# VectorE's order in two SwiGLU output stages: a panel's remainders and sums ahead of the finished pair's output sums

## The chip, the cores and the metric

The kernel runs on one core of a Trainium2 chip, in one launch. The metric is the device time of a run in microseconds (us), lower is better. About 0.5% of it is what a measurement of this kernel can tell from no change.

## What is computed

Two stacks of transformer blocks over one sequence of 512 tokens and width 1024: first two layers (layer 0 with sparse attention, layer 1 with a recurrent mixer), each followed by a SwiGLU block, then one more layer of another kind. What matters here is the SwiGLU of the two layers:

```python
def _swiglu(h, w_in, w_out):
    gate, up = jnp.split(h @ w_in, 2, axis=-1)
    return (jax.nn.silu(gate) * up) @ w_out
# for each layer: x = x + _swiglu(_rmsnorm(x, norm2[i]), w_ffn_in[i], w_ffn_out[i])
```

The hidden width is 2816 = 22 x 128, and `w_out` is 2816 x 1024. All inputs are f32.

## The kernel before

**Two-part numbers.** Every f32 matrix that TensorE multiplies is split into a high half in f16 and a low half (the remainder) in bf16, and a product is three matmuls: high x high, high x low, low x high. For weights the split is done in the kernel, panel by panel: a panel is loaded into one of three slots of `wring`, ScalarE casts it into `w_hi` (L1879), VectorE writes the remainder into `w_lo` (L2478). `w_hi` and `w_lo` have three buffers (units).

**The output stage.** The product with `w_out` saves matmuls by a scheme of Strassen's kind: output tiles and hidden tiles are taken in pairs, and seven products of 256 columns stand for eight. The 8 output tiles of 128 features make four pairs, n = 0 to 3. Each pair sums over 11 hidden tiles, in three panels of 4, 4 and 3 tiles (panels 0, 1 and 2 of the pair). Of each panel, seven combinations of weights are needed. Three are the loaded blocks ("plain"); four come from sums. So a panel has three splits, in this order, on both engines:

- plain: ScalarE casts three blocks (128x1536), VectorE takes the remainder;
- first: VectorE makes sums in `wring` (L2471, then L2474 and L2476), ScalarE casts two blocks (128x1024), VectorE takes the remainder;
- second: the same for the other two blocks.

For a panel of three tiles the widths are 1152 and 768. The function `split_to(m)` of an engine carries on that engine's splits up to number m; both engines go through the splits in the same order. `split_next(pairs, pr, i)` names the last split of the panel after panel i: in pair n, i = 0 stands for panel 1, i = 1 for panel 2, and i = 2 for panel 0 of pair n + 1, or for the first panels of the next stage behind pair 3 (and, in layer 1, behind pair 1).

**When a weight buffer comes free.** A panel takes two units, one for the plain blocks and one for the sums. With three units, ScalarE's plain cast of a panel waits until TensorE has read the summed blocks of the panel before the last, and its first summed cast until TensorE has read the plain blocks of the last panel.

**TensorE** (`paired_sum`, matmuls at L1279) goes through the panels and waits for the remainder of each split. Banks alternate between pairs, so a pair's results can stay in their banks while the next pair is computed: only pair 2 (layer 0) and pair 3 wait for the results of the pair two before.

**Behind a pair.** ScalarE copies two of the products (L2146) into `pair_t`. VectorE's `pair_added` (L2773) adds the products up and adds them to the residual `xT`: six sums and two updates at L2789, whose semaphore is `evac_v`. Then ScalarE's `normed` prepares the next norm: for each of the two features' tiles it waits for `evac_v`, writes the high half (`high`, L1897) and the squares (`square`, L1909); POOL adds up the squares (L1074), and VectorE writes the low half (`low`, L2497). In layer 1 `normed` squares twice, and for pairs 2 and 3 it squares only at the end.

**The order on ScalarE**, which the change leaves as it is, for pair n:

```python
for i in range(len(pr["ps"])):
    split_to(split_next(pairs, pr, i))
    if i == 0 and pr["n"] and not (pr["n"] == 2 and f is ffn[1]):
        normed(pairs[pr["n"] - 1])
```

So `normed` of pair n - 1 stands between the casts of panel 1 and those of panel 2 of pair n. In layer 1 the cross-attention's memory work (`mem2_jobs`) stands between pairs 1 and 2; there TensorE waits for `pair_added` of pair 1 before it makes the row sums of the memory's norm (L1240), and `normed` of pair 1 is done there.

**The order on VectorE**, before: for pair n, splits of panel 1, low halves of pair n - 1, splits of panel 2, splits of panel 0 of the next pair, `pair_added` of pair n.

Of the kernel before, what the change touches and what calls it, by code (L numbers as in the profile page):

```python
# [116 lines left out]
def block_stack(nc, a, out, upto=None):  # L117
    ctx = ExitStack()
    with ctx:
# [574 lines left out]
        def swiglu(l):  # L694
            nm = deferred(xT, hF, ("norm2", l * KC), [acc_a], rows=rsb[:, :])
            jobs = []
            wi = a["w_ffn_in"][l]
            for e_, b in enumerate(PAIRED):
                w = split_panel(KC, 2 * P, *[
                    ((lambda s, o=o: s.rearrange("p (k n) -> p k n", k=KC)[:, :, o * P:o * P + P]),  # L700
                     wi[:, o * FH + b * P:o * FH + b * P + P].rearrange("(k p) n -> p k n", p=P)) for o in range(2)])
                jobs.append((feature_tile(w, 0, P, hF, "v"), feature_tile(w, P, P, hF, "v"), e_))
            return [nm, jobs, [], l]
# [8 lines left out]
        ffn = [swiglu(0)]  # L712
# [1744 lines left out]
        def _(dve):  # L2457
# [5 lines left out]
            def split_to(m):  # L2463

                while at[0] <= m:
                    w = splits[at[0]]
                    raw, hi, lo_ = w["flat"]
                    if w["sums"] == "first":
                        q4, ns = w["raw"], w["nsum"]
                        dve.wait_ge(split_lo, at[0])  # L2470
                        V.tensor_tensor(q4[:, 0:4:3, :], q4[:, 0:2, :], q4[:, 3:4, :].broadcast_to([P, 2, q4.shape[2]]),  # L2471
                                        ALU.add).then_inc(w_sum, 1)
                        dve.wait_ge(w_sum, ns + 1)
                        V.tensor_tensor(q4[:, 1, :], q4[:, 1, :], q4[:, 0, :], ALU.add).then_inc(w_sum, 1)  # L2474
                        dve.wait_ge(w_sum, ns + 2)
                        V.tensor_tensor(q4[:, 2, :], q4[:, 2, :], q4[:, 1, :], ALU.add).then_inc(w_sum, 1)  # L2476
                    dve.wait_ge(split_hi, at[0] + 1)
                    V.tensor_tensor(lo_, raw, hi, ALU.subtract).then_inc(split_lo, 1)  # L2478
                    at[0] += 1

            def tile_in(t):
                if t.split is not None:
                    split_to(splits_until(t.split + AHEAD, t.split))
                dve.wait_ge(acc_full, t.n + 1)

            def copy_out(t, dst, v, scale=1.0):
                tile_in(t)
                if isinstance(scale, float) and scale == 1.0:
                    V.tensor_copy(dst, v).then_inc(evac_v, 1)  # L2489
                else:  # L2490
                    V.tensor_scalar(dst, v, scale, None, ALU.mult).then_inc(evac_v, 1)

            def low(dn, k):

                n = dn["n"]
                dve.wait_ge(d_hi, dn["c"] + k + 1)
                V.scalar_tensor_tensor(dn["dst"][1][:, k, 0:n], dn["src"][:, k, 0:n], dgain(dn, k), dn["dst"][0][:, k, 0:n],  # L2497
                                       ALU.mult, ALU.subtract).then_inc(d_lo, 1)
# [258 lines left out]
            def pair_mixed(l, i):  # L2757

                b11, b21, b22, t1, t3, t2, t4, b12 = (QB[i % 2][:, j, :] for j in range(8))
                dve.wait_ge(q_prod, l * FT + 2 * i + 2)  # L2760
                V.tensor_tensor(QB[i % 2][:, 3:5, :], QB[i % 2][:, 0:4:2, :], QB[i % 2][:, 7:8, :].broadcast_to([P, 2, M]),
                                ALU.subtract).then_inc(pair_sum, 1)
                dve.wait_ge(pair_sum, 2 * (l * FP + i) + 1)
                V.scalar_tensor_tensor(t2, b22, -1.0, t1, ALU.mult, ALU.subtract).then_inc(pair_sum, 1)
                dve.wait_ge(pair_sum, 2 * (l * FP + i) + 2)
                V.scalar_tensor_tensor(t4, t2, -1.0, b21, ALU.mult, ALU.subtract).then_inc(q_mix, 1)

            def pair_low(l, i):

                dve.wait_ge(q_hi, l * FP + i + 1)  # L2770
                V.tensor_tensor(pair_in[1][i], QB[i % 2][:, 0:NSET, :], pair_in[0][i], ALU.subtract).then_inc(q_lo, 1)  # L2771

            def pair_added(l, pr):  # L2773

                k = 2 * pr["n"]
                ts, (x0, x1, x2, x3) = pr["ts"], [sets(bank[b_][:]) for b_ in pr["banks"]]
                p1, p5, y_, u2, u3, c21, c22 = (pair_t[:, j, :] for j in range(7))
                dve.wait_ge(first_copied, 4 * l + pr["n"] + 1)
                dve.wait_ge(acc_full, ts[0].n + 1)
                link(V.tensor_tensor(u2, x1[:, 0, :], p1, ALU.add))  # L2780
                V.tensor_tensor(y_, u2, p5, ALU.add)
                link(V.tensor_tensor(u3, x1[:, 1, :], u2, ALU.add))
                V.tensor_tensor(c22, u3, p5, ALU.add)
                dve.wait_ge(acc_full, ts[1].n + 1)
                V.tensor_tensor(c21, x3[:, 0, :], u3, ALU.add)
                link(V.tensor_tensor(pair_t[:, 0:4:2, :], x2, pair_t[:, 0:4:2, :], ALU.add))
                for x_, c_, sc in ((sets(xT[:, k, :]), pair_t[:, 0:4:2, :], 1.0 / PROD_SCALE),
                                   (sets(xT[:, k + 1, :]), pair_t[:, 5:7, :], -1.0 / PROD_SCALE)):
                    V.scalar_tensor_tensor(x_, c_, sc, x_, ALU.mult, ALU.add).then_inc(evac_v, 1)  # L2789

            def swiglu_dve(f):
                nm, jobs, pairs, l, then = f
                for g_, u_, e_ in jobs:
                    i, hf = divmod(e_, 2)
                    tile_in(g_[0])
                    if e_ == 0:
                        dve.wait_ge(d_root, nm["r"] + 1)
                    if e_ >= 2:
                        dve.wait_ge(q_prod, l * FT + e_ - 1)
                    V.scalar_tensor_tensor(gate_b[e_ % 2], g_[2], 1.0 / HS, rsb[:, :], ALU.mult, ALU.mult).then_inc(evac_v, 1)  # L2800
                    if hf and i:
                        pair_low(l, i - 1)
                    tile_in(u_[0])
                    V.scalar_tensor_tensor(up_b[e_ % 2], u_[2], PROD_SCALE / HS, rsb[:, :], ALU.mult, ALU.mult).then_inc(evac_v, 1)  # L2804
                    dve.wait_ge(evac_v, u_[0].order + 1)
                    dve.wait_ge(silued, l * FT + e_ + 1)
                    if i >= 2:
                        dve.wait_ge(q_lo, l * FP + i - 1)
                    to = QB[i % 2][:, 1:3, :] if hf else QB[i % 2][:, 0:8:7, :]
                    V.tensor_tensor(to, sets(up_b[e_ % 2]), sets(gate_b[e_ % 2]), ALU.mult).then_inc(q_prod, 1)  # L2810
                    if hf:
                        pair_mixed(l, i)
                split_to(pairs[0]["ps"][0][0]["steps"][2]["m"])
                pair_low(l, FP - 1)
                if f is ffn[1]:
                    for k, t in enumerate(mem2_tiles):
                        if t.eng == "v":
                            copy_out(t, memT2[:, 2 * k:2 * k + 2, :], bank[t.bank][:].rearrange("p (k m) -> p k m", k=2))
                    split_to(pairs[0]["ps"][1][0]["steps"][2]["m"])
                    for k in range(KC):  # L2820
                        low(mem2_norm, k)
                for pr in pairs:
                    if pr["n"] == 2 and f is ffn[1]:
                        m = mem2_jobs[0][0].split
                        split_to(splits_until(m + AHEAD, m))
                        low(then, 2)
                        low(then, 3)
                        dve.wait_ge(d_root, mem2_norm["r"] + 1)
                        plain(mem2_jobs, rsbm2, 8)
                        split_to(pr["ps"][0][0]["steps"][2]["m"])  # L2830
                    for i in range(len(pr["ps"])):
                        split_to(split_next(pairs, pr, i))
                        if i == 0 and pr["n"] and not (pr["n"] == 2 and f is ffn[1]):
                            low(then, 2 * pr["n"] - 2)
                            low(then, 2 * pr["n"] - 1)
                    pair_added(l, pr)
                low(then, 6)
                low(then, 7)

# [87 lines left out]
            n, pending = 0, None  # L2927
# [360 lines left out]
```

## Time and profile before

| | |
|---|---|
| time, median of 3 runs | 2191.92 us (2186.8 to 2197.18) |
| time of the profiled execution | 2194.06 us |
| its span (first to last instruction) | 2192.2 us |
| TensorE busy | 2063.1 us (94%) |
| VectorE busy | 1296.7 us (59%) |
| ScalarE busy | 881.1 us (40%) |
| GpSimd (POOL) busy | 278.7 us (13%) |
| output stage of layer 0 | from 594.8 to 696.9 us |
| output stage of layer 1 | pairs 0 and 1 from 1364.6 us, pairs 2 and 3 until 1494.0 us |

Times in the rows are counted from the start of the span. PE is TensorE, DVE is VectorE, ACT is ScalarE. A group of instructions in the timeline gives start, duration from the first start to the last end, engine, line, operation, result and inputs, and their number; in brackets stands how long the engine was idle before it and what ended that, where it was idle for longer than a trifle. Neighbouring instructions of one engine can overlap by some 0.05 to 0.1 us, so times between starts are what adds up.

### The profile page before, as it was taken

What the parts mean: (1) busy time and instruction counts of PE and PEld (TensorE: products, weight loads), DVE (VectorE), ACT (ScalarE), POOL (GpSimd) and SP (SyncE); (2) the same over time, 40 slices, a digit from 0 to 9 for tenths busy, and PEclk for the clock granted to TensorE, in tenths of its full rate; (3) what the DMA queues carried; (4) which work ended last, traced back from release to release, by engine and by line L of the source; (5) the groups of instructions that cost most, each with busy time, mean ns of one, the idle gap of its engine ahead of it and who ended that gap; (6) DMA issues with size and microseconds to landing.
All of it is one profiled execution on the core that took longest, in us unless ns stands there. A gap on an engine that the chain in (4) does not pass through costs nothing.

```text
span 2192.2 us, 38166 instructions
## 1 busy us (share of the span) xinstructions
PE 2063.1 (94%) x16286; PEld 1213.8 (55%) x16409; DVE 1296.7 (59%) x1956; ACT 881.1 (40%) x1384; POOL 278.7 (13%) x343
## 2 busy tenths in 40 slices
PE   7998889999999999899999998999998989999998
PEld 3666554444587344789744444885565435444444
DVE  4875755555698367655445556876646465655221
ACT  4334764333344665322243333644345435223122
POOL 2321331000001010222210000111011122000000
PEclk9999999999999999999999999999999999999999
DMA  6451003333234212000033342433410021332220
GB/s 152 124 154 40 2 1 97 110 102 96 65 114 137 89 47 70 22 23 4 4 96 96 98 114 72 129 108 97 135 58 20 20 77 58 101 111 96 99 94 39
DMA packets 238797, 173.75 MB, mean 79 GB/s; under 512 B 21568, under 2 KB 225540, under 8 KB 238628
## 3 DMA queue, kind: packets, MB, share of 16 engines
q1 hardware_dynamic: 237722, 170.34, 26.3%
q8 instruction: 130, 2.13, 0.4%
q10 hardware_dynamic: 906, 0.96, 0.2%
q14 instruction: 39, 0.32, 0.0%
HBM read 169.18 MB, written 2.10 MB: 78 GB/s over the span
## 4 chain that ended last, share of the span: by engine, by line
PE 75%; DVE 12%; ACT 7%; issue 4%; POOL 1%; DMA 0%; ACTq 0%; DVEq 0%; SPq 0%; POOLq 0%
PE banks L1226 44%; PE banks L1314 8%; PE banks L1589 5%; PE banks L1279 4%; DVE w_lo L2478 3%; ACT w_hi L1879 2%; PE banks L1368 1%; PE banks L1601 1%; PE banks L1388 1%; PE banks L1346 1%; PE banks L1777 1%; PE banks L1329 1%; ACT arena L1981 1%; PE banks L1701 1%; DVE banks L2570 1%
## 5 line engine op out<-in xcount | busy, mean ns | idle before, releaser
L1226 PE MATMUL banks<-arena,w_hi 128*128 128x512 bf16 (+3 forms) x2099 | 615.6, 374 | 9.4 <-DVE arena L2497 5.3
L2478 DVE TENSOR_TENSOR w_lo<-wring,w_hi 128x2048 bf16<-128x2048 f32 (+5 forms) x210 | 400.3, 1909 | 312.4 <-ACT w_hi L1879 309.7
L1879 ACT ACTIVATE w_hi<-wring 128x2048 f16<-128x2048 f32 (+5 forms) x210 | 331.7, 1585 | 373.3 <-PE banks L1226 153.5
L1226 PE MATMUL banks<-arena,w_lo 128*128 128x512 f16 (+1 forms) x1080 | 404.1, 374 | 3.2
L1226 PEld LDWEIGHTS banks<-arena,w_hi 128*128 128x128 f16 x2160 | 211.5, 98 | 255.8 <-DVE arena L2497 8.2
L1074 POOL TENSOR_TENSOR arena<-arena,ntmp 128x512 f32<-128x512 f32 (+1 forms) x79 | 102.8, 1301 | 1232.7 <-ACT ntmp L1909 1226.8
L1226 PE MATMUL banks<-h_hi,w_hi 128*128 128x512 f16 (+1 forms) x576 | 220.0, 382 | 10.4 <-DVE w_lo L2478 5.7
L1226 PE MATMUL banks<-h_hi,w_lo 128*128 128x512 f16 (+1 forms) x576 | 219.5, 381 | 2.3 <-issue 0.2
L1279 PE MATMUL banks<-arena,w_hi 128*128 128x256 f16 x1232 | 204.2, 274 | 6.5 <-DVE arena L2489 5.9
L1226 PE MATMUL banks<-h_lo,w_hi 128*128 128x512 bf16 (+1 forms) x536 | 204.5, 381 | 0.0
L1226 PEld LDWEIGHTS banks<-arena,w_lo 128*128 128x128 bf16 x1080 | 106.1, 98 | 121.6 <-issue 1.1
L1279 PE MATMUL banks<-arena,w_lo 128*128 128x256 f16 x616 | 168.9, 274 | 0.0
L1314 PE MATMUL banks<-arena,w_hi 128*128 128x512 f16 (+1 forms) x497 | 149.0, 379 | 1.1 <-DVE arena L3249 1.1
L1279 PEld LDWEIGHTS banks<-arena,w_hi 128*128 128x128 f16 x1232 | 120.9, 98 | 22.2 <-DVE arena L2771 6.1
L2804 DVE SCALAR_TENSOR_TENSOR arena<-banks,rsb 128x512 f32<-128x512 f32 x44 | 30.4, 691 | 149.1 <-PE banks L1226 149.1
L1226 PEld LDWEIGHTS banks<-h_hi,w_hi 128*128 128x128 f16 (+1 forms) x576 | 56.8, 99 | 85.6 <-issue 15.7
L1589 PE MATMUL banks<-arena 64*64 64x64 f32 x2784 | 92.6, 220 | 6.8 <-ACT arena L2303 3.8
L1314 PE MATMUL banks<-arena,w_lo 128*128 128x512 f16 x256 | 97.0, 379 | 0.8
L1589 PEld LDWEIGHTS banks<-arena 64*64 64x64 f32 x2784 | 86.2, 135 | 15.8 <-ACT arena L2303 13.9
L1226 PEld LDWEIGHTS banks<-h_hi,w_lo 128*128 128x128 bf16 (+1 forms) x576 | 56.7, 98 | 69.0 <-issue 1.8
L1226 PEld LDWEIGHTS banks<-h_lo,w_hi 128*128 128x128 f16 (+1 forms) x576 | 56.6, 98 | 68.0 <-issue 5.0
L2104 ACT ACTIVATE arena<-arena 128x512 f32<-128x512 f32 x44 | 27.7, 630 | 164.2 <-DVE arena L2800 164.2
(430 smaller groups left out, 3062.8 us busy)
## 6 DMA issues: line engine op xcount, KB each, us to landing
wring<-in_w_ffn_in SPq DMA_DIRECT2D x88, 512.0 KB, 4.7
wring<-in_w_ff SPq DMA_DIRECT2D x32, 1024.0 KB, 5.2
wring<-in_w_ffn_out SPq DMA_DIRECT2D x64, 256.0 KB, 3.7
wring<-in_rw_w_in SPq DMA_DIRECT2D x11, 1024.0 KB, 5.3
wring<-in_w_in SPq DMA_DIRECT2D x11, 1024.0 KB, 5.2
wring<-in_nsa_w_in SPq DMA_DIRECT2D x7, 1024.0 KB, 6.4
wring<-in_w_ffn_out SPq DMA_DIRECT2D x32, 192.0 KB, 3.0
wring<-in_w_mem_kv SPq DMA_DIRECT2D x4, 1024.0 KB, 5.3
```

What stands on the lines that cost most here:

```text
L1074: nc.gpsimd.tensor_tensor(acc, acc, ntmp[:, u % 2, 0:dn["n"]], ALU.add).then_inc(d_sum, 1)
L1226: last = mm(v, p[0], p[1], start=(i == 0), stop=(i == len(prods) - 1))
L1279: last = mm(v, wk[a_], pair_in[b_][k0 + k][:, st, :], start=b not in begun_banks, stop=(w is ps[-1][0] and k == kk - 1 and a_ == 1), skip_ ...
L1314: last = mm(bank[t.bank][:], w[a_][:, k, c * P:c * P + P], h[b_][:, k0 + k, :], start=(k0 + k == 0 and i == 0), stop=(w is ps[-1][0] and k ...
L1329: last = mm(o, q[a_], k[b_], start=(i == 0), stop=(i == 2))
L1346: mm(v, p[0], p[1], start=(i == 0), stop=False, skip_group_check=True)
L1368: last = nc.tensor.transpose(bank[4 + w][:, t * P:t * P + P], g["P"][w][:, t * P:t * P + P], ident[:])
L1589: last = mm(out_bank[hs, o:o + HD], lf(hs, j), rf(hs, j), start=True, stop=True)
L1879: A(hi, raw, ACT.Copy).then_inc(split_hi, 1)
L2104: A(gate_b[e_ % 2], gate_b[e_ % 2], ACT.Silu).then_inc(silued, 1)
L2478: V.tensor_tensor(lo_, raw, hi, ALU.subtract).then_inc(split_lo, 1)
L2804: V.scalar_tensor_tensor(up_b[e_ % 2], u_[2], PROD_SCALE / HS, rsb[:, :], ALU.mult, ALU.mult).then_inc(evac_v, 1)
```

## The change

On VectorE, `pair_added` of pair n - 1 is called in pair n, behind the splits of panel 1, and the two low halves of pair n - 1 one panel later, behind the splits of panel 2. Pair 3, and pair 1 of layer 1 (behind which the memory work comes), keep their `pair_added` at their own end. Nothing else is touched: ScalarE's, TensorE's, POOL's and SP's programs are the same.

```diff
@@ -2828,12 +2828,16 @@
                         dve.wait_ge(d_root, mem2_norm["r"] + 1)
                         plain(mem2_jobs, rsbm2, 8)
                         split_to(pr["ps"][0][0]["steps"][2]["m"])
+                    held = pr["n"] and not (pr["n"] == 2 and f is ffn[1])
                     for i in range(len(pr["ps"])):
                         split_to(split_next(pairs, pr, i))
-                        if i == 0 and pr["n"] and not (pr["n"] == 2 and f is ffn[1]):
+                        if i == 0 and held:
+                            pair_added(l, pairs[pr["n"] - 1])
+                        if i == 1 and held:
                             low(then, 2 * pr["n"] - 2)
                             low(then, 2 * pr["n"] - 1)
-                    pair_added(l, pr)
+                    if pr["n"] == 3 or pr["n"] == 1 and f is ffn[1]:
+                        pair_added(l, pr)
                 low(then, 6)
                 low(then, 7)
```

## Rows read from the trace of the kernel before

**Rows 1.** The page: busy time, and shares of the chain that ended last.
```profile
PE 2063.1 (94%) x16286; PEld 1213.8 (55%) x16409; DVE 1296.7 (59%) x1956; ACT 881.1 (40%) x1384; POOL 278.7 (13%) x343
...
PE 75%; DVE 12%; ACT 7%; issue 4%; POOL 1%; DMA 0%; ACTq 0%; DVEq 0%; SPq 0%; POOLq 0%
```

**Rows 2.** Windows: stretch; length, busy us of each engine; granted clock, DMA.
```profile
594.80:696.90 102.10, 101.50 (x926) 90.16 (x924) 95.40 (x104) 49.41 (x53) 7.54 (x5) 1.00 0.36 102
...
1423.00:1428.00 5.00, 5.00 (x32) 3.88 (x31) 5.00 (x4) 2.68 (x5) 3.96 (x2) 0.66 0.79 205
```

**Rows 3.** Chain that ended last, 1440 to 1500 us: start, us, what.
```profile
1443.67 46.52 PE banks L1279 x426
```

**Rows 4.** Timeline of TensorE: layer 0, and before the row sums in layer 1.
```profile
604.73 0.38 PE L1279 MATMUL banks<-arena,w_hi 128*128 128x256 f16 x2 [0.39 <-DVE w_lo L2478]
...
1422.60 0.70 PE L1240 MATMUL banks<-arena,ones 128*128 128x256 f32 x2 [2.61 <-DVE xT L2789]
```

**Rows 5.** Timeline of VectorE in the output stage of layer 0.
```profile
622.41 0.42 DVE L2780 TENSOR_TENSOR arena<-banks,arena 128x256 f32<-128x256 f32 x1
...
626.26 1.75 DVE L2478 TENSOR_TENSOR w_lo<-wring,w_hi 128x1536 bf16<-128x1536 f32 x1
628.04 1.23 DVE L2471 TENSOR_TENSOR wring<-wring 128x1024 f32<-128x1024 f32 x1
...
630.64 2.43 DVE L2478 TENSOR_TENSOR w_lo<-wring,w_hi 128x1024 bf16<-128x1024 f32 x2
632.99 1.41 DVE L2497 SCALAR_TENSOR_TENSOR h_lo<-xT,cols,h_hi 128x512 bf16<-128x512 f32 x2
635.16 1.58 DVE L2478 TENSOR_TENSOR w_lo<-wring,w_hi 128x1152 bf16<-128x1152 f32 x1 [0.77 <-ACT w_hi L1879]
...
641.20 1.76 DVE L2478 TENSOR_TENSOR w_lo<-wring,w_hi 128x1536 bf16<-128x1536 f32 x1 [0.41 <-ACT w_hi L1879]
...
660.87 2.42 DVE L2478 TENSOR_TENSOR w_lo<-wring,w_hi 128x1152 bf16<-128x1152 f32 x1
...
694.74 2.63 DVE L2478 TENSOR_TENSOR w_lo<-wring,w_hi 128x2048 bf16<-128x2048 f32 x2 [0.84 <-ACT w_hi L1879]
697.29 0.42 DVE L2780 TENSOR_TENSOR arena<-banks,arena 128x256 f32<-128x256 f32 x1
```

**Rows 6.** Timeline of ScalarE in the same stage.
```profile
621.62 1.48 ACT L1879 ACTIVATE w_hi<-wring 128x1536 f16<-128x1536 f32 x1
...
633.98 1.15 ACT L1879 ACTIVATE w_hi<-wring 128x1152 f16<-128x1152 f32 x1
...
647.15 1.47 ACT L1879 ACTIVATE w_hi<-wring 128x1536 f16<-128x1536 f32 x1
...
700.65 0.72 ACT L1897 ACTIVATE h_hi<-xT,cols 128x512 f16<-128x512 f32 x1 [5.15 <-DVE xT L2789]
...
702.93 1.90 ACT L1879 ACTIVATE w_hi<-wring 128x2048 f16<-128x2048 f32 x1
```

**Rows 7.** Timeline of POOL in the same stage.
```profile
658.55 3.52 POOL L1074 TENSOR_TENSOR arena<-arena,ntmp 128x512 f32<-128x512 f32 x2 [23.03 <-ACT ntmp L1909]
```

**Rows 8.** Timeline of ScalarE in the output stage of layer 1.
```profile
1392.83 1.47 ACT L1879 ACTIVATE w_hi<-wring 128x1536 f16<-128x1536 f32 x1
...
1402.92 0.71 ACT L1897 ACTIVATE h_hi<-xT,cols 128x512 f16<-128x512 f32 x1
...
1406.41 1.15 ACT L1879 ACTIVATE w_hi<-wring 128x1152 f16<-128x1152 f32 x1
...
1469.57 1.47 ACT L1879 ACTIVATE w_hi<-wring 128x1536 f16<-128x1536 f32 x1
```

**Rows 9.** Timeline of VectorE in the same stage.
```profile
1414.80 4.50 DVE L2478 TENSOR_TENSOR w_lo<-wring,w_hi 128x2048 bf16<-128x2048 f32 x2 [0.84 <-ACT w_hi L1879]
1419.21 0.42 DVE L2780 TENSOR_TENSOR arena<-banks,arena 128x256 f32<-128x256 f32 x1
...
1494.42 0.42 DVE L2780 TENSOR_TENSOR arena<-banks,arena 128x256 f32<-128x256 f32 x1
```

## The prediction

> **What bounds the kernel now.** I read the page first: TensorE is busy for 94% of the span and carries 75% of the chain that ended last, VectorE 12% [rows 1]. The change touches only the two SwiGLU output stages, about 102 us each, so the rest is a constant unless it is shifted. Next the windows of the layer 0 stage: TensorE is busy for 101.50 of 102.10 us and VectorE for 95.40 [rows 2]. Two engines are nearly full, and the reader should keep both numbers: 0.60 us is all that can be won on TensorE inside this stage.
>
> Then the chain's pieces, for TensorE's pace: 426 matmuls in 46.52 us are 0.1092 us each [rows 3]. A panel of four tiles is 7 x 4 x 3 = 84 matmuls, 9.17 us; the last panel of a pair has three tiles, 63 matmuls, 6.88 us; a pair is 25.2 us. The matmul at 604.73 starts panel 1 of pair 0 [rows 4], so pair 0 ends at 604.73 + 9.17 + 6.88 = 620.8, pair 1 at 646.0, and pair 2 would end at 671.2. These are TensorE's due times.
>
> **The costs, from the timeline of VectorE and ScalarE in layer 0.** One four-tile panel costs VectorE 6.73 us when nothing interrupts it: the plain remainder starts at 626.26, the sums at 628.04, the other two remainders at 630.64, and the next work at 632.99 [rows 5]. A three-tile panel costs 641.20 - 0.41 - 635.16 = 5.63 us. The output sums of a pair cost 626.26 - 622.41 = 3.85 us, two low halves 1.33 us (1.41 less the overlap of pipelined instructions; a gap of 0.77 follows, put down to ScalarE) [rows 5]. On ScalarE a cast is followed by its remainder 1.18 us later for three tiles (633.98 to 635.16) and about 1.5 us later for four (the cast takes 1.47 to 1.48) [rows 5, 6]. The `normed` work (two high halves, two squares) starts 3.36 us after the sums begin (697.29 to 700.65) and holds ScalarE for 2.28 us (700.65 to 702.93) [rows 5, 6].
>
> **The change, part by part.** No instruction, transfer or wait is added or removed; VectorE's order changes. SP's queue, POOL's program and ScalarE's program keep their order; panel loads are released by panels' last remainders and can move by a microsecond or two, and none of them was late in layer 0.
>
> *Moved earlier.* Panel 1 of the next pair no longer waits behind 3.85 us of sums. It can't start at once: its cast needs the weight buffer that TensorE frees at the end of the pair (620.8), and stands at 621.62 [rows 6], so the remainder starts at 623.13, not 626.26. TensorE wants this panel at 620.8 + 9.17 = 630.0, and even now has it at 628.04. This gains slack where there was slack.
>
> *Moved later.* The sums now start at the panel's end. On ScalarE the program still says: casts of panel 1, then `normed` of the finished pair, then casts of panel 2. `normed` waits for the sums. So the casts of panel 2, and with them VectorE's own next remainder, are now behind sums that are behind panel 1. Before, the sums were long done when panel 1's casts ended; `normed` ran at once, and panel 2's cast stands at 633.98 [rows 6]. The new cycle, start of panel 1 to start of the next panel 1:
>
> 6.73 (panel 1) + 3.36 (sums until `normed` can start) + 2.28 (`normed`) + 1.18 (cast) + 5.63 (panel 2) + 1.33 (low halves) + 7.46 (panel 0 of the next pair, ScalarE's copy and cast) = 27.97 us.
>
> The last term is 647.15 + 1.51 - 641.20, the path through ScalarE [rows 5, 6]. VectorE stands still for about 3 us of it, between the end of the sums (3.85) and the cast of panel 2 (6.82). The cycle is 2.8 us longer than TensorE's 25.2.
>
> Layer 0, then: panel 1 starts at 623.13, 651.10 and 679.07 for pairs 1, 2 and 3. Panel 2 has its plain remainder at start + 6.73 + 6.82 (3.36 + 2.28 + 1.18) + 1.6: 638.3 in pair 1 (due 639.2, in time), 666.3 in pair 2 (due 664.4, about 2 us late), 694.2 in pair 3 (due, after the first delay, about 692, again 2 to 3 us late). The last output sums start at 679.07 + 6.73 + 6.82 + 5.63 + 1.33 + 2.55 (the remainders of the next stage's panels, 694.74 to 697.29) = 702.1, against 697.29 [rows 5]: +4.8 us. Everything that follows (norm, row sums, next projection) hangs on these sums, so it shifts whole.
>
> *Contention.* POOL's adds overlap VectorE: with POOL busy from 658.55, the remainder of panel 2 took 2.42 us where it took 1.58 [rows 5, 7]. In the new order the adds fall mostly into VectorE's 3 us of standing, and overlap the start of panel 2 by some 0.6 us. Bounds are 0 and 0.84 per pair for pairs 2 and 3; I take 0.3 each, since most of the overlap is gone. Layer 0: +5.4 us, between 4.8 and 6.5. The Trainium skill ("SBUF — State Buffer", Who interferes with whom) says that a VectorE instruction with two SBUF inputs and a GpSimd instruction that reads SBUF exclude each other for the whole instruction. The rows agree that both stretch; by that rule a pair could pay one whole add, 1.76 us by [rows 7], in place of 0.3, and the total would be 11 us in place of 8.
>
> *Layer 1, pairs 0 and 1.* The cast stands at 1392.83, so panel 1 starts at 1394.34 and the sums at 1401.07. `normed` has six operations here, 3.49 us (1402.92 to 1406.41) [rows 8]. The remainder of panel 2 starts at 1401.07 + 3.36 + 3.49 + 1.18 = 1409.1 instead of 1407.6 (1406.41 + 1.18), 1.5 us later, with POOL beside it as before (5.63 + 0.75). Then 1.33 us of low halves, which used to come earlier, and 4.41 us for the two following panels [rows 9]: pair 1's sums, which stay where they were, start at 1421.25 instead of 1419.21 [rows 9]. TensorE stands waiting for exactly these sums before the memory work (2.61 us, until 1422.60) [rows 4], so +2.0 us goes on the path.
>
> *Layer 1, pairs 2 and 3.* Panel 1 starts at 1469.57 + 1.5 = 1471.07, sums at 1477.8, `normed` is two operations without squares (about 1.3 us), panel 2 starts 1.3 us later than now and still well ahead of its due time. Only the last sums move: 1494.9 for 1494.42 [rows 8, 9], +0.5 us.
>
> Sum: 5.4 + 2.0 + 0.5 = +8 us. The profiled execution took 2194.06 us (span 2192.2); the same kernel's median is 2191.92. I put the sum on the median: 2200.
>
> **Rivals.**
>
> *TensorE sets the end, the move helps.* If ScalarE's casts of panel 2 did not wait for the sums, only TensorE's 0.60 us of gaps [rows 2] and about 0.4 us before the last sums (697.29 against TensorE's end at 696.9, where the window closes) could be won: 2191, range 2190 to 2192. For it: TensorE is 99% busy and VectorE's work is the same. Against it: the order on ScalarE is written out. It would be right if panel 2's remainder followed panel 1's by little more than now (8.9 us, 626.26 to 635.16 [rows 5]), plus the sums, and not by 13.6 us.
>
> *The clock falls as well: slower by over 0.5%.* After the wait of 2.61 us in layer 1 the granted clock was 0.66 on average over 1423 to 1428 [rows 2, 4]: half speed (1.2 of 2.4 GHz) for 3.4 us, 1.7 us lost. Layer 0 gets two new waits of 2 to 3 us in the middle of panels. If both bring that fall and nothing hides it, plus the upper bounds of contention, 8 + 3.4 + 1.1 = 12.5: 2204 to 2205. Against it: in pair 2 the late panel would be late for TensorE anyway, and in pair 3 the last sums (702.7) wait for VectorE rather than for TensorE, which ends at 701.7 plus at most 1.7. So I count the fall at nothing and keep it as the bound. It decides only if TensorE ends pair 3 more than about 2.5 us behind my 701.7. The Trainium skill ("TensorE: Matmul & The Clock Gate", What's actually happening) says that throttled is the default and activity lifts it; by its rule a wait of this kind costs half of the throttled time, 1.7 us each, as the row has it.
>
> *Slack absorbs most.* If ScalarE or VectorE is quicker between the pieces than I add up (0.1 us at each of a dozen hand-overs), or pairs 1 to 3 catch up, the stage loses 2 to 4 us: 2194 to 2196. For it: the first late pair is late by only 2 us.
>
> **How the numbers follow.** Longer cycle as worked out, 2197 to 2203: 0.60. Clock or contention on top, 2203 to 2208: 0.18. Partly absorbed, 2193 to 2197: 0.17. TensorE sets the end, 2190 to 2193: 0.05. Leaving a tenth out on either side gives 2194 to 2208. Faster by over 0.5% would need 11 us, and no gap in these stages offers that: 0.02. The bound for slower is 2202.9, which cuts into my likeliest case: 0.23. About 0.5% is what a measurement of this kernel can tell from no change.
>
> **What the new profile would show.** Right: in pairs 1 to 3 the sums (L2780) follow the last remainder of panel 1; VectorE idles 2.5 to 3 us before the 128x1152 remainder, released by ScalarE's cast; ScalarE waits 3 to 5 us for L2789 before its first high half; TensorE waits at the start of panel 2 in pairs 2 and 3 of layer 0; in layer 1 TensorE's wait before the row sums is 3 to 5 us, not 2.61. Wrong: if that idle time of VectorE isn't there, my serial chain is wrong, and the time stays at 2192.

## The result, and the profile after

The changed kernel takes 2199.59 us (median of 20 runs, 2194.12 to 2201.57), the kernel before 2192.93 us (median of 20 runs on the same chips, 2186.8 to 2197.18). The ratio is 1.0031, 95% interval 1.0024 to 1.0038: 6.7 us or 0.3% slower, within what was called no change beforehand, and a loss that so many runs still resolve. The forecast was 2200, range 2194 to 2208.

The page hardly shows it, as for any change of order alone. Busy times and parts of the chain, to be held against [rows 1]:

```profile
PE 2063.5 (94%) x16286; PEld 1214.3 (55%) x16409; DVE 1292.8 (59%) x1956; ACT 881.2 (40%) x1384; POOL 277.8 (13%) x343
...
PE 74%; DVE 13%; ACT 8%; issue 4%; POOL 1%; ACTq 0%; DMA 0%; DVEq 0%; POOLq 0%
```

TensorE's work is the same (2063.5 for 2063.1), VectorE's is 3.9 us smaller, and the span is 6.0 us longer (2198.2 for 2192.2). So waits grew, and the page can't say where. The timeline of VectorE in pair 2 of layer 0 can:

```profile
650.93 1.76 DVE L2478 TENSOR_TENSOR w_lo<-wring,w_hi 128x1536 bf16<-128x1536 f32 x1 [0.63 <-ACT w_hi L1879]
...
657.67 0.42 DVE L2780 TENSOR_TENSOR arena<-banks,arena 128x256 f32<-128x256 f32 x1
...
660.31 1.29 DVE L2789 SCALAR_TENSOR_TENSOR xT<-arena,xT 128x512 f32<-128x512 f32 x2
664.50 1.75 DVE L2478 TENSOR_TENSOR w_lo<-wring,w_hi 128x1152 bf16<-128x1152 f32 x1 [2.90 <-ACT w_hi L1879]
...
670.21 1.40 DVE L2497 SCALAR_TENSOR_TENSOR h_lo<-xT,cols,h_hi 128x512 bf16<-128x512 f32 x2
...
678.97 1.76 DVE L2478 TENSOR_TENSOR w_lo<-wring,w_hi 128x1536 bf16<-128x1536 f32 x1 [0.63 <-ACT w_hi L1879]
...
702.10 0.42 DVE L2780 TENSOR_TENSOR arena<-banks,arena 128x256 f32<-128x256 f32 x1
```

VectorE ends the sums at 661.60 and then stands for 2.90 us until ScalarE has cast panel 2. ScalarE, in the same stretch:

```profile
661.04 0.72 ACT L1897 ACTIVATE h_hi<-xT,cols 128x512 f16<-128x512 f32 x1 [4.54 <-DVE xT L2789]
661.67 0.61 ACT L1909 ACTIVATE ntmp<-xT 128x512 f32<-128x512 f32 x1
662.19 0.71 ACT L1897 ACTIVATE h_hi<-xT,cols 128x512 f16<-128x512 f32 x1
662.80 0.61 ACT L1909 ACTIVATE ntmp<-xT 128x512 f32<-128x512 f32 x1
663.32 1.15 ACT L1879 ACTIVATE w_hi<-wring 128x1152 f16<-128x1152 f32 x1
```

Read the two together: ScalarE waits 4.54 us for the sums, does the finished pair's four operations, and only then the cast (663.32) that VectorE needs. Each engine waits for the other in turn. TensorE pays (starts of panel 2 in pairs 2 and 3, then the row sums of layer 1 with two waits before them):

```profile
666.30 0.39 PE L1279 MATMUL banks<-arena,w_hi 128*128 128x256 f16 x2 [1.77 <-DVE w_lo L2478]
...
694.33 0.39 PE L1279 MATMUL banks<-arena,w_hi 128*128 128x256 f16 x2 [2.40 <-DVE w_lo L2478]
...
1414.61 0.39 PE L1279 MATMUL banks<-arena,w_hi 128*128 128x256 f16 x2 [0.96 <-DVE w_lo L2478]
...
1422.22 0.38 PE L1226 MATMUL banks<-arena,w_hi 128*128 128x256 f16 x2 [0.47 <-issue]
...
1427.62 1.22 PE L1240 MATMUL banks<-arena,ones 128*128 128x256 f32 x2 [2.62 <-DVE xT L2789]
```

Windows of the kernel after: the stage of layer 0, the stretch behind the row sums, and two stretches of later work (length; busy PE, PEld, DVE, ACT, POOL; granted clock).

```profile
594.80:701.70 106.90, 102.12 (x926) 89.84 (x924) 92.01 (x104) 49.74 (x53) 6.33 (x5) 1.00 0.34 99
1426.00:1436.00 10.00, 8.38 (x47) 6.63 (x48) 8.44 (x9) 5.80 (x12) 6.65 (x4) 0.66 0.84 235
715.00:760.00 45.00, 42.55 (x169) 16.66 (x170) 15.53 (x23) 28.73 (x45) 1.08 (x1) 0.96 0.35 105
1680.00:1740.00 60.00, 50.94 (x250) 27.65 (x250) 29.18 (x41) 28.15 (x41) 13.96 (x11) 0.91 0.06 18
```

In layer 0 the same 926 matmuls take 106.90 us with 4.78 us of gaps, where 102.10 us held 0.60 [rows 2]; the clock is 1.00 in both, so this is waiting and nothing else. The last sums stand at 702.10 for 697.29.

**Where the 6.0 us of span went.** I cut both executions at the first matmul of panel 1 in layer 0 (604.73 before, 604.77 after), the last sums of layer 0, the first matmul of layer 1's stage, its last sums, and the end:

| stretch, us | before | after | difference |
|---|---|---|---|
| start to 604.7 | 604.73 | 604.77 | +0.0 |
| layer 0, panel 1 to last sums | 92.56 | 97.33 | +4.8 |
| last sums to layer 1's stage | 667.34 | 665.39 | -1.9 |
| layer 1, first matmul to last sums | 129.79 | 133.58 | +3.8 |
| last sums to the end | 697.78 | 697.13 | -0.7 |

The two stages lose 8.6 us and the untouched work gives 2.6 back. Most of the first give-back is one clock stretch. The same window of the kernel before:

```profile
715.00:760.00 45.00, 42.38 (x161) 16.09 (x162) 14.62 (x22) 28.67 (x44) 1.08 (x1) 0.92 0.23 70
```

The granted clock over 715 to 760 us was 0.92 before and 0.96 after. One less the granted clock, times the length, is the full speed lost: 1.8 us in these 45 us after, against 3.6 before. In layer 1 it went the other way: 0.66 over 10 us after is 3.4 us lost, 0.66 over 5 us before [rows 2] was 1.7.

The stage lengths (the second and fourth lines) are a sharper instrument than the medians, since they leave out what other stages' clock does. Each comes from one profiled execution, but kernels with the same order in a stage agree in it to 0.13 us: in layer 0 before, 4 and 6 (92.53 to 92.56) and after, 3 and 8 (97.33 to 97.46), in layer 1 before and 3 (129.79, 129.76) and after and 4 (133.58, 133.48). What they do not leave out is the clock inside the stage itself, and in layer 1 it matters: over the first 10 us of that stage it was between 0.71 and 0.80 from kernel to kernel, which is up to 0.9 us, and behind the row sums it differs too. Differences of less than 1 us in layer 1 are read with that in mind. I use the lengths for the experiments.

### The profile page after: what moved, and what is told of

Read it like the earlier page. It is cut to its first block, busy times and chain, and to the rows that moved or that the text cites. A ratio compares the mean times of both kernels' runs of the same rounds, so it can differ in the third digit from the quotient of the medians.

```text
span 2198.2 us, 38166 instructions
## 1 busy us (share of the span) xinstructions
PE 2063.5 (94%) x16286; PEld 1214.3 (55%) x16409; DVE 1292.8 (59%) x1956; ACT 881.2 (40%) x1384; POOL 277.8 (13%) x343
## 4 chain that ended last, share of the span: by engine, by line
PE 74%; DVE 13%; ACT 8%; issue 4%; POOL 1%; ACTq 0%; DMA 0%; DVEq 0%; POOLq 0%
PE banks L1226 44%; PE banks L1314 8%; PE banks L1589 5%; PE banks L1279 3%; DVE w_lo L2478 3%; ACT w_hi L1879 2%; PE banks L1368 2%; PE banks L1601 1%; PE banks L1388 1%; PE banks L1346 1%; PE banks L1777 1%; PE banks L1329 1%; ACT arena L1981 1%; PE banks L1701 1%; DVE wring L2471 1%
```

## The experiments

Ratios are to the kernel before, with 95% intervals. Each ratio is taken against its own set of runs of the kernel before, whose median lay between 2191.33 and 2193.58 us, so medians of different lines compare only to within a microsecond or two, and the ratios decide. The last two columns are the length of the two stages, worked out from the starts of the same instructions:

| kernel | median us | ratio | layer 0 | layer 1 |
|---|---|---|---|---|
| before | 2192.93 | | 92.56 | 129.79 |
| after | 2199.59 | 1.0031 [1.0024, 1.0038] | 97.33 | 133.58 |
| 1 normed later | 2194.38 | 1.0003 [0.9994, 1.0013] | 93.14 | 130.13 |
| 2 low halves only | 2191.03 | 0.9994 [0.9983, 1.0004] | 92.78 | 130.77 |
| 3 layer 0 only | 2197.74 | 1.0022 [1.0013, 1.0031] | 97.35 | 129.76 |
| 4 layer 1 only | 2192.82 | 1.0007 [0.9997, 1.0018] | 92.54 | 133.48 |
| 5 squares later | 2196.64 | 1.0024 [1.0012, 1.0035] | 98.42 | 132.55 |
| 6 sums before the panel | 2187.28 | 0.9982 [0.9972, 0.9992] | 92.53 | 127.30 |
| 7 narrow adds | 2191.44 | 1.0004 [0.9989, 1.0018] | 94.43 | 131.56 |
| 8 change and early sums | 2191.94 | 0.9994 [0.9986, 1.0003] | 97.46 | 129.30 |
| 9 both orders and early sums | 2186.68 | 0.9976 [0.9963, 0.9989] | 93.14 | 126.88 |

**1. ScalarE's order follows VectorE's.** In the changed kernel, `normed` moves behind the casts of panel 2:

```diff
                         split_to(split_next(pairs, pr, i))
-                        if i == 0 and pr["n"] and not (pr["n"] == 2 and f is ffn[1]):
+                        if i == 1 and pr["n"] and not (pr["n"] == 2 and f is ffn[1]):
                             normed(pairs[pr["n"] - 1])
```

> The changed kernel, with ScalarE's normed of the finished pair moved one panel later too, behind the casts of panel 2. Serial chain (my theory): the casts of panel 2 no longer wait for the output sums, VectorE's 2.9 us of standing before the 128x1152 remainder is gone, and the cycle falls from 28.0 to about 26.3 us; layer 0's last sums start near 697.7 us on the scale of the kernel before, and the time is that of the kernel before within 2 us, 2191 to 2195. Late low halves (rival): the low halves come no earlier than in the changed kernel, so the time stays at 2197 or more. Clock (rival): it follows the waits, so it can't be told apart here except by the granted clock.

VectorE in pair 3 of layer 0:

```profile
685.90 1.30 DVE L2789 SCALAR_TENSOR_TENSOR xT<-arena,xT 128x512 f32<-128x512 f32 x2
687.11 1.35 DVE L2478 TENSOR_TENSOR w_lo<-wring,w_hi 128x1152 bf16<-128x1152 f32 x1
...
692.43 2.42 DVE L2497 SCALAR_TENSOR_TENSOR h_lo<-xT,cols,h_hi 128x512 bf16<-128x512 f32 x2
```

The remainder follows the sums with nothing between, and TensorE has no wait left at panel 2 of pairs 2 and 3. Of layer 0's 4.8 us, 0.6 are left, and the loss as a whole is gone (1.0003). So the loss is not in VectorE's new order; it is in that order against ScalarE's old one. The rest of 0.6 is not in the low halves: they take 1.62, 2.43 and 2.42 us here beside POOL's adds, and took 1.41, 2.43 and 3.53 before. What grew are VectorE's stands for ScalarE's casts, from 2.4 us in the three pairs to 4.1 (each over 0.3 us counted), while its operations lose some 1.3 us less beside POOL.

**2. Only the low halves move.** In the kernel before, the condition of `low` becomes `i == 1`, and the sums stay where they were.

> The kernel before, with the two low halves alone moved behind the splits of panel 2; the output sums stay at the pair's end. Serial chain: nothing on ScalarE waits longer, the low halves fall partly into VectorE's gap before panel 0, so no change: within 1.5 us of before. Late low halves: this is the part that costs, 4 to 7 us slower.

VectorE in pair 2 of layer 0:

```profile
661.63 1.76 DVE L2478 TENSOR_TENSOR w_lo<-wring,w_hi 128x1152 bf16<-128x1152 f32 x1 [2.09 <-ACT w_hi L1879]
```

VectorE now stands 2.09 us before this remainder, nearly as long as in the changed kernel, and it costs 0.2 us (layer 0: 92.78). A wait of this size on VectorE is nearly harmless by itself; in the changed kernel it hurts since 3.9 us of sums stand ahead of it. The rival "the late low halves are what costs" falls for layer 0. In layer 1 the stage is 1.0 us longer (130.77), but 0.6 of it stands already at pair 0's sums (29.63 us from the stage's first matmul, for 28.99), ahead of the first step that moved: the clock over the stage's first 10 us was 0.71 there and 0.78 before. The 0.35 us left come between the sums of pairs 0 and 1, where the low halves no longer fill the wait for ScalarE's cast. The ratio does not show it (0.9994).

**3 and 4. One layer at a time.** `moved` chooses the layer with the new order (`ffn[0]`, then `ffn[1]`):

```diff
+                    moved = f is ffn[0]
...
+                        if i == 0 and held and moved:
+                            pair_added(l, pairs[pr["n"] - 1])
+                        if i == (1 if moved else 0) and held:
...
-                    pair_added(l, pr)
+                    if not moved or pr["n"] == 3 or pr["n"] == 1 and f is ffn[1]:
+                        pair_added(l, pr)
```

> The change in layer 0 only. Serial chain: layer 0's last sums start 4.8 us later as in the changed kernel, and the whole is 4 to 5 us slower than before. If the difference came mostly from the wait for the sums before layer 1's memory work, this run would be at most 2 us slower.

> The change in layer 1 only. Serial chain: pair 1's sums start 2 us later and TensorE waits for them before the memory work, pair 3's sums 0.5 us later; with what the clock adds behind the wait, 2 to 4 us slower than before. Together with the run of layer 0 only this should give the whole change, about 7 us. If layer 1 costs nothing (its part of the sum was an accident of the profiled execution), the time is that of before within 1 us.

Layer 0 alone has the whole stage loss (97.35) and 4.8 us by ratio. Layer 1 alone has its stage loss too (133.48), but by ratio only 1.5 us, interval -0.7 to 3.9, below what was expected. The two add up to 6.3 of the 6.7 us. That layer 1's 3.7 us come out as 1.5 in the ratio is not settled: the interval reaches the full loss, and in the profiled execution the span was 1.9 us over that of before (2194.1), so some came back behind the stage.

**5. The squares alone move behind panel 2's casts** (in the changed kernel):

```diff
                         if i == 0 and pr["n"] and not (pr["n"] == 2 and f is ffn[1]):
-                            normed(pairs[pr["n"] - 1])
+                            normed(pairs[pr["n"] - 1], False)
+                        if i == 1 and pr["n"] and not (pr["n"] == 2 and f is ffn[1]):
+                            squared(pairs[pr["n"] - 1])
```

`normed(..., False)` writes the high halves, `squared` the squares.

> The changed kernel, with ScalarE's squares alone moved behind the casts of panel 2; the high halves stay in front of them. Serial chain: the part of normed between sums and cast falls by 1.04 us per pair in layer 0 and by 2.26 us in layer 1; the cycle of layer 0 is 26.9 us, and of the some 7 us of slowdown 2 to 3 are left: 2194 to 2196. A wait that had nothing to do with normed's length would leave the time at 2199.

VectorE, then POOL, in pair 2 of layer 0 (this kernel's lines are numbered 8 higher on VectorE, so L2505 is the low half):

```profile
665.22 1.36 DVE L2486 TENSOR_TENSOR w_lo<-wring,w_hi 128x1152 bf16<-128x1152 f32 x1 [1.85 <-ACT w_hi L1879]
...
670.54 3.44 DVE L2505 SCALAR_TENSOR_TENSOR h_lo<-xT,cols,h_hi 128x512 bf16<-128x512 f32 x2
```

```profile
670.23 3.20 POOL L1074 TENSOR_TENSOR arena<-arena,ntmp 128x512 f32<-128x512 f32 x2 [25.43 <-ACT ntmp L1909]
```

The wait fell from 2.90 to 1.85 us, the 1.05 us of the squares, as the serial chain says. But the stage grew, from 97.33 to 98.42. The low halves took 3.44 us for the 1.40 of the changed kernel (2.42 in pair 1, 3.44 in pair 3 as well): 5.1 us more over three pairs, against 3.1 us of shorter waits and 0.9 of shorter remainders (1.36 for 1.48, 1.75 and 1.74). That is +1.1, and +1.1 was measured. POOL's adds of the same squares now run beside them. The gain was paid back on another engine's account, which I had not expected. In layer 1 the stage is 1.0 us shorter. By the whole time this kernel can't be told from the changed one (1.0024 for 1.0031, intervals that overlap; expected were 2194 to 2196, its median is 2196.64), and its profiled execution (2202.0) was 5.4 us above its own median.

**7. The same with POOL's adds made small.** In kernel 5 the adds of this norm's squares in layer 0 take 32 of 512 columns, so most of that norm's row sums are left out; all other work is there.

```diff
-            sums(n1b)
+            sums(n1b, None, 32)
```

> The kernel with the squares later, with POOL's adds for the norm behind layer 0 cut from 512 to 32 columns, so most of that norm's row sums is left out; they are shorter at the tail too, so it is read at the stage, not by its total. In the run with the squares later VectorE's standing fell by 1.04 us per pair, but the low halves took 2.42 and 3.44 us instead of 1.41 with POOL busy beside them, and the last sums of layer 0 started 1.0 us later than in the changed kernel. Contention (theory): with short adds the low halves take 1.4 to 1.7 us in all pairs and the last sums start about 3 us earlier than in that run, 2 us earlier than in the changed kernel. Rival: the low halves are long because of ScalarE's activity or their place behind the remainders; then they keep 2.4 to 3.4 us and the sums don't move.

VectorE, then POOL, in pair 2 of layer 0:

```profile
668.92 1.41 DVE L2505 SCALAR_TENSOR_TENSOR h_lo<-xT,cols,h_hi 128x512 bf16<-128x512 f32 x2
```

```profile
668.61 1.17 POOL L1074 TENSOR_TENSOR arena<-arena,ntmp 128x32 f32<-128x32 f32 x2 [25.67 <-ACT ntmp L1909]
```

The low halves are back at 1.41 us and the stage at 94.43: 4.0 us shorter than with full adds, and 2.9 shorter than the changed kernel. Against the changed kernel the waits before panel 2 are 3.1 us shorter and the remainders 0.9, and 1.0 us goes into new stands for ScalarE's casts behind the low halves (0.2, 0.2 and 0.6 us). That the low halves are stretched by POOL's adds, and not by ScalarE or by their place, is thereby shown, not argued.

**6. The other way round, where sums are truly waited for.** TensorE stood 2.61 us for pair 1's sums in layer 1 [rows 4]; in the kernel before they move ahead of all but the first of the memory's remainders:

```diff
+                    early = pr["n"] == 1 and f is ffn[1]
                     for i in range(len(pr["ps"])):
+                        if i == 2 and early:
+                            split_to(pr["ps"][2][0]["steps"][2]["m"] + 1)
+                            pair_added(l, pr)
                         split_to(split_next(pairs, pr, i))
...
-                    pair_added(l, pr)
+                    if not early:
+                        pair_added(l, pr)
```

> The kernel before, with one edit at the place where TensorE waits for VectorE: in layer 1 the output sums of pair 1 stand ahead of the remainder of the second memory panel, not behind it. Theory: the sums start at about 1417.1 and not 1419.2 us, TensorE's wait of 2.61 us before the row sums shrinks to about 0.5 us, and the stretch at half clock behind it is gone or moved: 2 to 4 us faster than before. Rival: the second memory panel is then late by 3.85 us and TensorE waits there instead (at the third memory job), so the time does not change.

VectorE, TensorE, and the window behind the row sums:

```profile
1414.04 2.29 DVE L2478 TENSOR_TENSOR w_lo<-wring,w_hi 128x2048 bf16<-128x2048 f32 x1 [0.84 <-ACT w_hi L1879]
1416.32 0.42 DVE L2780 TENSOR_TENSOR arena<-banks,arena 128x256 f32<-128x256 f32 x1
...
1420.18 5.56 DVE L2478 TENSOR_TENSOR w_lo<-wring,w_hi 128x2048 bf16<-128x2048 f32 x2
```

```profile
1419.71 0.70 PE L1240 MATMUL banks<-arena,ones 128*128 128x256 f32 x2 [0.50 <-DVE xT L2789]
```

```profile
1423.00:1433.00 10.00, 9.15 (x85) 7.94 (x84) 8.88 (x6) 5.86 (x9) 6.79 (x4) 1.00 0.73 211
```

The sums begin at 1416.32 and not behind the second remainder, the wait is 0.50 us, and the clock stays at 1.00. The stage is 2.5 us shorter and the kernel faster than before (0.9982, some 4 us); the stage accounts for 2.5 of them.

**8 and 9. The same edit on the changed kernel, and on kernel 1:**

```diff
+                        if i == 2 and pr["n"] == 1 and f is ffn[1]:
+                            split_to(pr["ps"][2][0]["steps"][2]["m"] + 1)
+                            pair_added(l, pr)
                         split_to(split_next(pairs, pr, i))
...
-                    if pr["n"] == 3 or pr["n"] == 1 and f is ffn[1]:
+                    if pr["n"] == 3:
                         pair_added(l, pr)
```

> The changed kernel, with pair 1's output sums of layer 1 also put ahead of the second memory panel's remainder. Theory: in the changed kernel these sums start 2.2 us later than before; now they start 2.2 us earlier than in the changed kernel, TensorE's wait before the row sums is gone or under 1 us, and 2 to 5 us of the 7 are won back: 2194 to 2198. Layer 0's cost of nearly 5 us stays. Rival: if the time behind layer 1's memory work is set by ScalarE or POOL, the win is under 1 us.

> The run with normed moved later on ScalarE too, plus the early sums of pair 1 in layer 1. Theory: the first costs nothing against before and the second gains about 4 us, so it comes out with the run of early sums alone, 2186 to 2190. If the two orders get into each other's way in layer 1 (normed's six operations now stand right before the casts of the memory panels), it is 2 us slower than that.

Kernel 9 came out as expected and with kernel 6 it is the fastest (2186.68 and 2187.28, intervals that overlap). Kernel 8 won back some 8 us (1.0031 to 0.9994) where 2 to 5 were expected. Its stage in layer 1 is 4.3 us shorter than after (129.30 for 133.58): 2.3 us of it before pair 1's sums and 2.0 behind them, where the lower clock is gone. The rest came later. Two windows of kernel 8:

```profile
715.00:760.00 45.00, 42.69 (x180) 17.02 (x178) 15.70 (x24) 31.10 (x46) 1.08 (x1) 1.00 0.31 96
1680.00:1740.00 60.00, 52.09 (x244) 27.25 (x241) 29.28 (x40) 27.22 (x38) 13.96 (x11) 0.97 0.08 26
```

In 1680 to 1740 us the clock is 0.97 where the changed kernel has 0.91, 3.6 us of full speed. In all three kernels with the early sums the stretch from the last sums to the end is shorter, by 3.0 to 3.5 us against the kernel that each was made from (694.13 for 697.13; 694.31 for 697.78; 693.94 for 697.06), although no instruction differs there. But kernel 7, which has no early sums, shows it too: 0.97 in the same window and 694.8 us to the end. So this can't be put down to the early sums, and what keeps the clock up at 1700 us in some executions no run here tells.

Kernel 8 also shows what a fall of the clock costs in layer 0. TensorE's wait at panel 2 of pair 3 is 2.42 us there, as after, but behind it the lower level came for 3.4 us:

```profile
694.00:698.00 4.00, 4.00 (x24) 2.94 (x22) 3.89 (x7) 3.35 (x3) 0.00 (x0) 0.57 0.02 4
```

The stage is 97.46 us all the same, for 97.33: the last sums start when VectorE is through with its own work there, and not when TensorE is.

## Why the prediction was right, point by point

- **The serial chain** (sums, `normed`, cast, remainder): right in kind and size. The sum gave a cycle of 27.97 us; panel 1 starts at 623.17, 650.93 and 678.97 in the trace, cycles of 27.76 and 28.04, against 623.13, 651.10 and 679.07 foretold. VectorE's standing, put at about 3 us, was 2.89 to 2.90. Kernel 1 takes the chain away and the loss with it.
- **TensorE's new waits**: about 2 us in pair 2 and 2 to 3 us in pair 3; measured 1.77 and 2.40.
- **Layer 0's term** was +5.4 (4.8 to 6.5); measured +4.8. The 0.6 us too much is the contention term, most of which was counted twice. Against a clean remainder (1.36 us) the loss was 0.12 us in pair 1 and 0.39 and 0.38 in pairs 2 and 3 (1.48, 1.75 and 1.74). But the 5.63 us of panel 2 in the sum came from a remainder of 1.58 us, with one of POOL's adds beside it, so 0.2 us a pair was in the cycle already; panel 2 took 5.44, 5.71 and 5.71 us. In pair 2 POOL's two adds run from 662.36 to 665.04 beside it. What the sum did not carry as an item is that the low halves become cleaner (1.40 and 1.41 us; before, the same pair took 2.43 and 3.53 us beside POOL). That gain was in the sum only by using the clean 1.33 us for each. The Trainium skill ("SBUF — State Buffer", Who interferes with whom) has a VectorE instruction with two SBUF inputs and a GpSimd instruction that reads SBUF shut each other out for a whole instruction, which I priced at up to 1.76 us a pair. The trace does not contradict it, but the price was too high: here 0.54 us of an add was left when the remainder began, and 0.39 us was lost: no more than what is left counts. In kernel 5, beside two whole adds, the two low halves lost 2.0 us.
- **Layer 1, pair 1**: +2.0 us foretold for the sums. From the stage's first matmul to these sums it is 56.75 us after and 54.58 before, +2.2, with some 0.3 of it from the clock in the stage's first 10 us (0.75 after, 0.78 before).
- **What was off.** The sentence that TensorE's wait before the row sums becomes 3 to 5 us was wrong: it is 2.62, as before. TensorE itself came 2.15 us later, 1.4 of it by the waits of 0.96 and 0.47 us ahead of it, which I had not worked out for layer 1; no other single wait there is over 0.2 us. The 2 us are on the path all the same, as a later arrival and not as a longer last wait. Kernel 2 puts some 0.35 of them on the late low halves. Next, the clock: with the same wait the lower level lasted twice as long (6.8 us for 3.4), a term that the sum had only as a rival, and one that I looked for in layer 0. There the two new waits brought no fall in this execution (clock 1.00), and in kernel 8 one that cost the stage nothing, as the argument against the rival had it. From pair 1's sums to the last sums of layer 1 the kernels fall into three groups, by the time at the lower level around the row sums: 74.55 to 74.81 us with none (6, 8, 9), 75.19 to 75.41 with 3.4 us (before, 1, 2, 3, 7), 76.79 to 76.92 with 6.8 us (after, 4, 5). Kernels 5 and 7 have the same order in layer 1 and lie 1.5 us apart, so of the growth from 75.21 to 76.83 nearly all is the clock. Pairs 2 and 3, put at +0.5, gave 0.2 at most (kernel 8 against kernel 6, 74.81 for 74.57).
- **What made 6.7 out of 8.** The stages lost 8.6 us by the traces, against 7.9 summed up: layer 0 came out 0.6 below its term, pair 1 of layer 1 0.2 above, the clock some 1.4 above and pairs 2 and 3 some 0.3 below. The untouched stages then gave 2.6 us back in the profiled execution, 1.8 of it through the clock at 715 to 760 us. The sum counted the rest of the kernel as a constant. It is one only to within 2 or 3 us.
- **Luck.** The forecast of 2200 met 2199.59 to 0.4 us, and part of that is luck. The sum was put on a median of three runs, 2191.92; on that of 20 runs, 2192.93, it would have given 2201. The difference was 6.7 where 8 was forecast, and it came from terms that missed in both directions.
- **The rivals.** "TensorE sets the end" fell with ScalarE's 4.54 us of waiting. "Slack absorbs most" fell in the stages and came true in a small part behind them. The clock rival had the right thing in the wrong place, and at less than half its price.

## What to carry to other kernels

When two engines run through one written-out order and hand work to each other, moving a step on one engine alone turns their overlap into a chain: look for what stands behind the moved result's consumer on the other engine, and move that with it (kernel 1: the ratio goes from 1.0031 to 1.0003). Move first what the bounding engine really stands waiting for (kernel 6: -0.2%), and ask, for each step that is freed or delayed, what it will then run beside (kernel 5 gave 3 us of shorter waits back to POOL's adds). Measure such effects by the length of the stage between two named instructions, since the clock's stretches in other stages add or take 2 to 3 us.

## What the hardware showed that I had not expected

- Waits of TensorE of nearly one length left different clocks. In layer 0, behind 2.40 us, the granted clock stayed at 1.00 after; behind 2.42 us in kernel 8 the lower level came for 3.4 us. Around the row sums of layer 1 it lasted 3.4 us before and 6.8 after, with waits of 2.61 and 2.62 us; in kernel 6, behind a wait of 0.50 us, it did not come.
- Stretches at the lower level in stages that no edit touched came and went by 3.4 us from kernel to kernel, and four kernels (6, 7, 8 and 9) had some 3 us less than the others between the last sums of layer 1 and the end, one of them without the edit that the other three share. (Kernel 4, at 696.3, lies between.)
- Two adds of POOL that took 2.67 us, with a remainder of VectorE beside their last 0.5 us, took 3.20 beside two low halves, and these took 3.44 in place of 1.41 us: VectorE paid four times as much as POOL.
